# A decoder trunk on eight cores: the opening's second weight block later, outputs by three engines, weights stored in blocks

## The diff under test

The weights are rearranged on the host so that each block of 256 columns (512 for `w_branch_out`) is contiguous for each partition, 16 KB of fp32. In the opening both blocks go through the same staging view, the second one is loaded behind tile 1 of x, and its casts and matmuls come after chunks 0 and 1 of tiles 0 and 1. Half of the scaled x comes from ScalarE instead of a quarter. Near the end a side load is issued right behind its main load. In `out_part` four of the sixteen chunks go through ScalarE (column) and GpSimd (factor).

```diff
+    w_in = nc.dram_tensor("w_in", [DEPTH, IN_COLS // 256, 128, 4096], F32, kind="ExternalInput").ap()
+    w_bo = nc.dram_tensor("w_branch_out", [DEPTH, 3, 4, 128, 4096], F32, kind="ExternalInput").ap()
...
         def load_main(src2d, kch):
-            DMA("pool", ring[:, s, 0:kch, :], src2d.rearrange("(k p) c -> p k c", p=128), [], [r_ring[s]], f"ring{s}")
+            DMA("pool", ring[:, s, 0:kch, :], src2d.rearrange("p (k c) -> p k c", c=256), [], [r_ring[s]], f"ring{s}")
...
-                 for v in (yb[:, :, :], xn[:, 8:16, :])]
+                 for v in (yb[:, :, :],)] * 2
...
-                DMA("sp", stage[s][:, 8 * i:8 * i + 8, :], src[:, 8 * i:8 * i + 8, :], [], [r_w0[2 * s + i]], f"w{2 * s + i}")
+                DMA("sp", stage[s][:, 8 * i:8 * i + 8, :], src[:, 8 * i:8 * i + 8, :], [], [r_w0[2 * s + i]] + (r_yb if s else []), f"w{2 * s + i}")
...
         stage_load(0)
         x_load(0)
+        stage_cast(0, 0, "dve")
+        stage_cast(0, 1, "act")
+        x_load(1)
         stage_load(1)
-        x_load(1)
         x_load(2)
         DMA("sp", icnt[:, :], icnt_d, [], [r_icnt], "icnt")
-        stage_cast(0, 0, "dve")
-        stage_cast(0, 1, "act")
-        stage_cast(1, 0, "pool")
-        stage_cast(1, 1, "pool")
...
-                        [r_x[t][k // 4], r_par, r_rst[t], r_ring[1]] + r_rs + r_h[k], [r_xn[k]] if t == 2 else [])
+                        [r_x[t][k // 4], r_par, r_rst[t]] + r_rs + r_h[k], [r_xn[k]] if t == 2 else [])
+            def piece(t, i4, banks, sb):
+                lo, hi = XT[t]
+                q = i4 % 2
+                ACT(sqv[q], h[:, 4 * i4:4 * i4 + 4, lo:hi], AF.Square,
+                    [r_x[t][i4]] + [r for k in range(4 * i4, 4 * i4 + 4) for r in r_h[k]], [r_sqv[q]])
+                for k in range(4 * i4, 4 * i4 + 4):
+                    xg, src, reads = acc[:, k, lo:hi], h[:, k, lo:hi], [r_x[t][i4], r_par] + r_h[k]
+                    if k % 2:
+                        ACT(xg, src, AF.Copy, reads, [r_xgt[t][k]], scale=norm_col(l, k))
+                    else:
+                        TS(xg, src, norm_col(l, k), None, ALU.mult, None, reads, [r_xgt[t][k]])
+                    for c in range(2):
+                        gate_mm(c, t, k, banks + c)
+                for k in range(4 * i4, 4 * i4 + 4):
+                    MM(psa[:, sb, 0:362], ones[:, :], sqv[q][:, k % 4, :], (k == 0), (k == 15), [r_ones, r_sqv[q]], [r_bank[sb]])
+
+            def stat(t, sb):
+                lo, hi = XT[t]
                 ACT(rs[:, lo:hi], psa[:, sb, 0:362], AF.Ln, [r_bank[sb], r_par], [r_rst[t]], scale=1.0 / D, bias=pcol(C_RMS_EPS))
                 ACT(rs[:, lo:hi], rs[:, lo:hi], AF.Exp, [r_rst[t]], [r_rst[t]], scale=-0.5)
+
+            def late_pair(t, banks):
+                for c in (2, 3):
+                    for k in range(16):
+                        gate_mm(c, t, k, banks + c - 2)
+
+            for t in range(2):
+                for i4 in range(4):
+                    piece(t, i4, 2 * t, 6 + t)
+                    if t:
+                        xn_part(0, range(4 * i4, 4 * i4 + 4))
+                stat(t, 6 + t)
+                gate_raw(0, t, 2 * t)
+                gate_raw(1, t, 2 * t + 1)
+            stage_cast(1, 0, "pool")
+            stage_cast(1, 1, "pool")
+            late_pair(0, 4)
+            late_pair(1, 0)
+            for i4 in range(4):
+                piece(2, i4, 2, 6)
+                xn_part(1, range(4 * i4, 4 * i4 + 4))
+                if i4 % 2:
+                    for c in (2, 3):
+                        gate_raw(c, i4 // 2, (4, 0)[i4 // 2] + c - 2)
+            stat(2, 6)
+            late_pair(2, 4)
+            gate_raw(0, 2, 2)
+            gate_raw(1, 2, 3)
+            xn_part(2, range(8))
+            gate_raw(2, 2, 4)
+            xn_part(2, range(8, 16))
+            gate_raw(3, 2, 5)
...
-        t_slots = [(ring[:, load_main(w_pg[l][:, q * 256:(q + 1) * 256], 16), :, :], r_ring[q % 2]) for q in (4, 5)] + late
-        t_sides = [(side[:, load_side(w_pp[l][:, q * 256:(q + 1) * 256]), :, :], r_side[q % 2]) for q in (4, 5)] + late_side
+        for q in (4, 5):
+            t_slots.append((ring[:, load_main(w_pg[l, q], 16), :, :], r_ring[q % 2]))
+            t_sides.append((side[:, load_side(w_pp[l, q]), :, :], r_side[q % 2]))
...
-                S.op("dve", "scalar_tensor_tensor",
-                     dict(out=h[:, k, lo:lo + n], in0=h[:, k, lo:lo + n], scalar=pcol(32 + k), in1=rs[:, lo:lo + n], op0=ALU.mult, op1=ALU.mult),
-                     r_h[k] + [r_par, r_rst[ti]], [r_o[i]])
+                hk = h[:, k, lo:lo + n]
+                if k % 4 == 1:
+                    ACT(hk, hk, AF.Copy, r_h[k] + [r_par], [r_o[i]], scale=pcol(32 + k))
+                    S.op("pool", "tensor_tensor", dict(out=hk, in0=hk, in1=rs[:, lo:lo + n], op=ALU.mult), [r_rst[ti], r_o[i]], [r_o[i]])
+                else:
+                    STT(hk, hk, pcol(32 + k), rs[:, lo:lo + n], ALU.mult, ALU.mult, r_h[k] + [r_par, r_rst[ti]], [r_o[i]])
```

More of the change, by code:

```diff
@@ L165, in build_program @@
     icnt_d = nc.dram_tensor("icnt", [128, 64], F32, kind="ExternalInput").ap()
[L166 to L171, removed]
+    w_in = nc.dram_tensor("w_in", [DEPTH, IN_COLS // 256, 128, 4096], F32, kind="ExternalInput").ap()
+    pool_w = nc.dram_tensor("pool_w", [DEPTH, 4, 128, 512], F32, kind="ExternalInput").ap()
+    w_bo = nc.dram_tensor("w_branch_out", [DEPTH, 3, 4, 128, 4096], F32, kind="ExternalInput").ap()
+    w_o = nc.dram_tensor("w_o", [DEPTH, 8, 128, 4096], F32, kind="ExternalInput").ap()
+    w_pg = nc.dram_tensor("w_ple_gate", [DEPTH, 8, 128, 4096], F32, kind="ExternalInput").ap()
+    w_pp = nc.dram_tensor("w_ple_proj", [DEPTH, 8, 128, 512], F32, kind="ExternalInput").ap()
     h_keep = nc.dram_tensor("h_keep", [6 * 128, TL], F32, kind="Internal").ap()
@@ L291, in load_main512 @@
             state["ring"] ^= 1
-            dst = ring[:, s, :, :].rearrange("p (k a) c -> p k (a c)", a=2)
-            DMA("pool", dst, src2d.rearrange("(k p) c -> p k c", p=128), [], [r_ring[s]], f"ring{s}")
+            DMA("pool", ring[:, s, :, :], src2d.rearrange("p (k c) -> p k c", c=256), [], [r_ring[s]], f"ring{s}")
             return s
@@ L298, in load_side @@
             state["side"] ^= 1
-            DMA("pool", side[:, s, :, :], src2d.rearrange("(k p) c -> p k c", p=128), [], [r_side[s]], f"side{s}")
+            DMA("pool", side[:, s, :, :], src2d.rearrange("p (k c) -> p k c", c=256), [], [r_side[s]], f"side{s}")
             return s
@@ L319, in build_program @@
         stage = [v.rearrange("p a t -> p (a t)").bitcast(F32)[:, 0:4096].rearrange("p (k c) -> p k c", c=256)
-                 for v in (yb[:, :, :], xn[:, 8:16, :])]
+                 for v in (yb[:, :, :],)] * 2
         def stage_load(s):
-            src = w_in[0][:, 7 * E + s * 256: 7 * E + s * 256 + 256].rearrange("(k p) c -> p k c", p=128)
+            src = w_in[0][7 * E // 256 + s].rearrange("p (k c) -> p k c", c=256)
             for i in range(2):
-                DMA("sp", stage[s][:, 8 * i:8 * i + 8, :], src[:, 8 * i:8 * i + 8, :], [], [r_w0[2 * s + i]], f"w{2 * s + i}")
+                DMA("sp", stage[s][:, 8 * i:8 * i + 8, :], src[:, 8 * i:8 * i + 8, :], [], [r_w0[2 * s + i]] + (r_yb if s else []), f"w{2 * s + i}")
         def x_load(t):
@@ L334, in stage_cast @@
             dst, src = ring[:, s, 8 * i:8 * i + 8, :], stage[s][:, 8 * i:8 * i + 8, :]
-            reads = [r_w0[2 * s + i]] + (r_yb if s == 0 else r_xn[8:16])
+            reads = [r_w0[2 * s + i]] + r_yb
             if eng == "act":
@@ L409, in first_gates @@
             sqv = [v[:, 0:1448].rearrange("p (k n) -> p k n", k=4) for v in
-                   (Tt[:, 5, :].bitcast(BF16), pTs[:, :, :].rearrange("p a t -> p (a t)"), Tt[:, 3, :].bitcast(BF16))]
-            r_sqv = [r_Ta[5], r_p, r_Ta[3]]
+                   (Tt[:, 5, :].bitcast(BF16), pTs[:, :, :].rearrange("p a t -> p (a t)"))]
+            r_sqv = [r_Ta[5], r_p]
             def w(c, k):
@@ L464, in first_gates @@
-            xn_part(2, range(16))
-            for t in range(3):
-                gate_raw(3, t, 3 + t)
+            def late_pair(t, banks):
[10 more added lines that the diff above has]
+                gate_raw(1, t, 2 * t + 1)
@@ L525, in build_program @@
             LO = R_out.lo
-            gate_slots = [0, 1] if l == 0 else [load_main(wl[:, 7 * E + j * 256: 7 * E + j * 256 + 256], 16) for j in range(2)]
+            gate_slots = [0, 1] if l == 0 else [load_main(wl[(7 * E + j * 256) // 256], 16) for j in range(2)]
             (first_gates if l == 0 else next_gates)(l, gate_slots)
@@ L535, in merge_branch @@
                         c0 = 9216 + b * 2048 + d0c * 128
-                        slot = load_main(wl[:, c0:c0 + 256], 16)
+                        slot = load_main(wl[(c0) // 256], 16)
                         for jj in range(2):
@@ L542, in merge_branch @@
                             bg(3)
```

(47 more changed lines are left out.)

## What the kernel has to compute

```python
def hybrid_layer(h, p_i, ...):
    xn = rms_norm(h, norm_g)
    proj = xn @ w_in                                   # 2048 -> 15360
    a_in, a_b, a_c, a_z, b_in, b_z, c_val, c_gate, c_z, gates = split(proj)
    y_a = a_b * causal_dwconv3(a_c * a_in) * silu(a_z)
    y_b = grouped(pooled(b_in) - b_in, pool_w) * pool_scale * silu(b_z)
    v = layer_norm(causal_dwconv31(c_val * sigmoid(c_gate)) + conv_c_b)
    y_c = silu(v) * silu(c_z)
    merged = sum(sigmoid(gates[n]) * (y[n] @ w_branch_out[n]) for n in range(3))
    h = h + merged @ w_o
    return h + sigmoid(h @ w_ple_gate) * (p_i @ w_ple_proj)

def reference(x, p, ...):
    h = x
    for i in range(2):
        h = hybrid_layer(h, p[i], ...)
    return rms_norm(h, final_norm_g)
```

## Baseline

| what | value |
|---|---|
| median of 3 runs | 2669.84 us (2667.37 to 2671.61) |
| profiled execution, its own time | 2671.01 us |
| its span, slowest core (7) | 2669.5 us |
| spans of the cores | 2652.8 to 2669.5 us |
| TensorE busy | 2593.6 us, 97% |
| VectorE, ScalarE, GpSimd busy | 1368.5, 420.4, 215.1 us |
| GpSimd's DMA queue | 341632 packets, 186.72 MB, 56.7% of 16 engines |

### One profiled run, no edit

The page is one execution under the profiler, slowest core; times in us unless marked ns, Lnnn a source line. Parts: engine busy times, 40 slices in busy tenths (PEclk is TensorE's granted clock), DMA queues, the critical chain, the costliest instruction groups (busy, mean ns, idle before and its releaser), DMA issues.

```text
span 2669.5 us, 33834 instructions; the slowest of 8 cores (2652.8 to 2669.5 us)
## 1 busy us (share of the span) xinstructions
PE 2593.6 (97%) x15274; PEld 1483.2 (56%) x15274; DVE 1368.5 (51%) x1254; ACT 420.4 (16%) x433; POOL 215.1 (8%) x206
## 2 busy tenths in 40 slices
PE   4899999999999999999999999999999999999997
PEld 2566666666666666666666655544554444444435
DVE  4656767555764431312447767756467524222246
ACT  4100001101101321012340000101111023011123
POOL 0000000000000000001100000000100000000110
PEclk9999999999999999999999999999999999999999
DMA  7666666565656555557566665655565566556683
GB/s 202 64 69 75 75 69 79 69 76 68 74 79 88 71 90 79 73 70 94 69 109 73 79 74 72 77 79 79 70 79 81 80 79 97 79 79 79 82 101 127
DMA packets 361680, 220.75 MB, mean 83 GB/s; under 512 B 4288, under 2 KB 356544, under 8 KB 361536
## 3 DMA queue, kind: packets, MB, share of 16 engines
q0 software_dynamic: 341632, 186.72, 56.7%
q1 hardware_dynamic: 19904, 31.86, 3.8%
HBM read 393.55 MB, written 11.72 MB: 152 GB/s over the span
## 4 chain that ended last, share of the span: by engine, by line
PE 91%; DMA 4%; DVE 3%; SPq 1%; ACT 1%; issue 0%; POOL 0%; DVEq 0%; POOLq 0%; ACTq 0%
PE psa L134 91%; DMA ring<-w_in 3%; DVE Tt L134 1%; DVE h L134 1%; DMA xn<-w_in 1%; SPq L134 1%; DVE xn L134 0%; DVE yb L134 0%; DMA side<-w_ple_proj 0%; ACT Tt L134 0%; DVE acc L134 0%; ACT L134 0%; POOL ring L134 0%; ACT acc L134 0%; ACT yb L134 0%
## 5 line engine op out<-in xcount | busy, mean ns | idle before, releaser
L134 PE MATMUL psa<-xn,ring 128*128 128x352 bf16 (+7 forms) x11072 | 1866.6, 330 | 13.1 <-DMA ring<-w_in 8.7
L134 PEld LDWEIGHTS psa<-xn,ring 128*128 128x128 bf16 x11072 | 1076.9, 97 | 796.6 <-issue 19.0
L134 DVE SCALAR_TENSOR_TENSOR h<-h,par_s 128x1056 f32<-128x1056 bf16 (+1 forms) x480 | 624.0, 1300 | 13.0
L134 DVE TENSOR_TENSOR Tt<-psa,Tt 128x1056 f32<-128x1056 f32 (+6 forms) x160 | 172.3, 1078 | 639.8 <-PE psa L134 595.7
L134 ACT ACTIVATE Tt<-psa 128x1056 f32<-128x1056 f32 (+8 forms) x232 | 226.9, 978 | 1664.8 <-PE psa L134 1635.5
L134 PE MATMUL psa<-yb,ring 128*128 128x352 bf16 (+1 forms) x1920 | 343.4, 339 | 0.0
L134 PE MATMUL psa<-acc,ring 128*128 128x352 bf16 (+2 forms) x1664 | 292.9, 337 | 35.2 <-DVE acc L134 29.4
L134 PEld LDWEIGHTS psa<-yb,ring 128*128 128x128 bf16 x1920 | 186.5, 97 | 153.0
L134 POOL DMA_DIRECT2D ring<-w_in x118 | 135.1, 1145 | 1616.5 <-PE psa L134 1539.2
L134 PEld LDWEIGHTS psa<-acc,ring 128*128 128x128 bf16 x1664 | 160.6, 98 | 165.7 <-DVE acc L134 36.3
L134 DVE TENSOR_TENSOR Tt<-Tt 128x1056 f32<-128x1056 f32 (+7 forms) x82 | 102.5, 1250 | 119.6 <-ACT Tt L134 118.2
(11 more groups left out here) (53 smaller groups left out, 507.0 us busy)
## 6 DMA issues: line engine op xcount, KB each, us to landing
ring<-w_in POOLq DMA_DIRECT2D x118, 1024.0 KB, 11.9
ring<-w_branch_out POOLq DMA_DIRECT2D x24, 1024.0 KB, 9.3
ring<-w_o POOLq DMA_DIRECT2D x16, 1024.0 KB, 9.9
ring<-w_ple_gate POOLq DMA_DIRECT2D x14, 1024.0 KB, 10.4
h<-xT SPq DMA_DIRECT2D x12, 724.0 KB, 13.2
outT<-h SPq DMA_DIRECT2D x8, 512.0 KB, 4.4
outT<-h SPq DMA_DIRECT2D x16, 256.0 KB, 2.2
h<-xT SPq DMA_DIRECT2D x6, 543.0 KB, 7.3
```

Of the source, the lines that this page charges most:

```text
L134: ins = getattr(eng, o.meth)(**o.kw)
```

## A guess before measuring

The prediction took TensorE, busy for 97% of the span, to bound the kernel. Opening 8, near the end 5 and tail 2 us summed to 15 us, hence 2655 us, range 2642 to 2666.

## On the chip

The edit saved 0.63% of the run time.

The kernel after took 2652.19 us (median of 5), before 2669.84 us; the ratio is 0.9937 with an interval of 0.9921 to 0.9952. The profiled execution took 2653.48 us, the span of its slowest core (6) is 2651.8 us, and the cores lie between 2643.4 and 2651.8 us.

What follows compares the result with a forecast made beforehand.

Steps and rivals of the forecast that it cites:

- the term for the opening: Opening: first block's slot comes free near 65 us, its refill takes 13 us, the body starts near 78 us: 8 us won.
- the middle: Body: a weight block lands in about 11.9 us, its 96 matmuls take roughly 15 us, so shorter loads save no time.
- the end: Near the end: the 6.36 us wait for side weights goes, some 2 us return at the next block: 4 to 5 us.
- the tail's 2 us: Last outputs: VectorE's twelve take 4.8 us instead of sixteen's 6.42 us, and the tile before sheds four: about 2 us.
- The way to slower: Opening: second block lands late behind tile 1's input, opening ends some 5 us later, about 2677 us; slower given 0.06.

## Looking back

### Why the prediction held, and where its reasons did not

**The main cause is the layout.** With the weights in blocks and everything else as before, the kernel took 2653.9 us against 2667.4 us on the same chip, 13.5 us, where the whole change gave 17.7 us. The prediction said that the long runs can't shorten the body, since a block lands in 11.9 us and its matmuls take 15 us, and gave them only 3 us of the opening's refill. Its sum of 15 us was close to the measured 17.7 us, but that is partly luck: the term for the opening came out right for a wrong reason, the middle gave 3.0 us that were put at nothing, the end gave more than forecast, and the tail's 2 us did not come.

**Opening: 8 us forecast, 8.2 us measured, by luck.** The prediction reasoned that the new order frees the first slot near 65 us and that its refill then takes 13 us. On the slowest core after the change the slot came free at 67.9 us and the refill took 10 us: two errors of 3 us that cancel. The order alone, on the old layout, took 2667.0 us against 2667.4 us (medians); over the cores the slot came free at 69.1 to 73.9 us and the body began at 79.0 to 86.7 us, no earlier than with the old order on the same chip (66.3 to 72.2 us and 77.6 to 85.6 us). The step that failed is the wait for the second block's cast: 5.58 us before, it did not go but became 7.49 us, since that block now lands behind tile 1's input and both casts, 3.85 us, run after it.

What moved the opening is the loads. In every trace with the old order the slot came free 30.4 to 31.5 us after GpSimd had cast the second block. With the weights in blocks and the old order this cast ended at 32.65 us instead of 38.77 us and the slot came free at 64.0 us instead of 70.0 us (slowest cores); with long runs for the first two blocks only it came free at 63.3 to 65.1 us over the cores. With all weights in blocks the refill on the slowest core took some 11 us instead of 16 us as well, and the body began at 71.8 to 75.6 us over the cores in the old order. In the whole change the casts ended at 47.34 us and the slot came free 20.5 us later: beside the layout alone, the new order cut the way from the cast to the release by 11 us and delayed the cast by 15 us.

The timeline row that shows what the order itself does is the start of the body after the whole change:

```profile
78.44 56.75 PE L134 MATMUL psa<-xn,ring 128*128 128x362 bf16 x353 [5.78 <-DVE xn L134]
```

On this core (7) TensorE waits 5.78 us for VectorE's `xn` and no longer for a load: in the new order only 32 matmuls lie between the last sum of squares and the body, and VectorE normalizes tile 2 from 69.8 to 78.4 us on this core. On four of the eight cores this is the wait that opens the body.

The Trainium skill ("DMA: Bandwidth & Descriptors", Specifications) gives 512 B as the least transfer for full rate. These weights were read in runs of 1 KB and written in runs of 512 B, and still gained: over the cores the median landing fell from 9.0 to 11.9 us to 7.9 to 10.6 us, with 29056 packets in place of 341632. Here the measurement decides; whether the length of the runs, the number of packets or the spacing of the rows does it was not separated.

**Middle: 0 us forecast, 3.0 us measured.** The core that set the time before had four small waits for blocks, 2.4 us together, and it entered the body at a lowered clock after its wait of 6.32 us. Its first window in the body (us; busy us and instructions of TensorE, its weight loads, VectorE, ScalarE, GpSimd; granted clock, DMA share, GB/s):

```profile
86.18:98.00 11.82, 11.82 (x61) 6.80 (x62) 1.29 (x1) 0.00 (x0) 0.00 (x0) 0.79 0.63 71
```

That is 61 matmuls at a granted 0.79, where the slowest core with the layout alone, after a wait of 1.75 us, ran 80 in 12.00 us at 1.00. With the layout alone the small waits are gone too, and the middle takes 2485.8 us on every core instead of 2485.8 to 2491.5 us. A median landing time below the time of a block's matmuls says little about the slowest loads of the slowest core. After the whole change the middle still takes 2487.2 to 2488.6 us: TensorE idles 3 to 6 us ahead of the body in the new order, and the clock falls (a granted 0.77 in the first 12 us of the body on the slowest core).

**End: 4 to 5 us forecast, 7.0 us measured.** The mechanism was right: the side weights no longer stand behind a main block, and 2.00 us came back at the next block. The missing term is the clock. Before, TensorE came out of the wait of 6.36 us at the lower level, and after the change it doesn't (timeline of the kernel before, core 7: start, us, engine, line, operation, count):

```profile
2588.50 5.89 PE L134 MATMUL psa<-xn,ring 128*128 128x512 bf16 x16
2594.23 0.59 PE L134 MATMUL psa<-pTs,side 128*128 128x512 bf16 x2
2594.66 3.62 PE L134 MATMUL psa<-xn,ring 128*128 128x512 bf16 x16
```

The window of that stretch in the kernel before (columns as in the window above):

```profile
2588.50:2600.00 11.50, 11.50 (x44) 4.74 (x43) 4.42 (x7) 2.23 (x4) 0.00 (x0) 0.80 0.01 1
```

The window that answers to it in the kernel after, core 6:

```profile
2577.00:2588.00 11.00, 11.00 (x53) 4.98 (x51) 6.34 (x9) 3.84 (x8) 0.00 (x0) 1.00 0.00 0
```

The same 16 matmuls take 5.89 us after the wait and 3.62 us later, 2.3 us more; the granted clock was 0.80 (part of it at 1.2 GHz) in that stretch and 1.00 in the one of after. With the order of the side loads changed alone the kernel took 2660.8 us against 2667.4 us (ratio 0.9977, 0.9967 to 0.9987).

**Tail: 2 us forecast, 0.6 us lost.** The prediction divided: 16 outputs in 6.42 us, so 12 in 4.8 us. They took 6.37 us, in the whole change and with this part alone (2669.5 us against 2667.4 us; ratio 1.0023, 0.9996 to 1.0050). The last token tiles and outputs took 49.6 to 50.1 us over the cores before and 50.2 to 50.6 us after. The windows of the last outputs, while GpSimd runs and after it has stopped (slowest core of after; the same columns):

```profile
2642.28:2645.99 3.71, 0.00 (x0) 0.00 (x0) 3.71 (x6) 1.56 (x4) 3.27 (x4) 0.50 0.54 184
2645.99:2648.65 2.66, 0.00 (x0) 0.00 (x0) 2.66 (x7) 0.00 (x0) 0.00 (x1) 0.50 0.87 301
```

Beside GpSimd's four, six VectorE outputs fill 3.71 us, 0.62 us each (one more lies across the cut); the others need about 0.4 us, as all did before. What GpSimd took off, VectorE lost while it ran. The Trainium skill ("SBUF — State Buffer", Who interferes with whom) says that a VectorE instruction with two inputs in SBUF contends with a GpSimd instruction that reads SBUF; both kinds are such here, and the trace agrees in that VectorE is slower only while GpSimd works. That it is this port was not isolated.

**The way to slower.** The prediction priced an opening that ends 5 us later at 2677 us. That does not follow from its own terms: 5 us more than before is 2675 us, and with the 7 us that it forecast for the end and the tail some 2668 us. Its first step, a second block that lands late behind tile 1's input, did happen; the long runs made up for it.

**What stays open.** In the middle the new order costs 1.3 us or more: with the old order and all the other parts it took 2485.8 to 2485.9 us on every core. Whether the order costs time in the whole, as the later start of the body (72.8 to 78.5 us against 73.1 to 76.3 us) suggests, was not compared on one chip: with the old order and the rest the kernel took 2648.4 us where the kernel before took 2663.4 us.

### What to carry to other kernels

Before a reordering is priced, look at what is at the head of the DMA queue: here the second block, read in short runs, was cast some 6 us later, and in the old order the release of the slot followed that cast at a nearly fixed distance, so that a rearrangement on the host gave more than the new order of work. A wait of TensorE can cost more than its length: the next sixteen matmuls took 2.3 us longer after the wait of 6.36 us, 1.7 us longer after one of 2.79 us and no longer after one of 2.00 us, so price both parts from the rows that follow it. A share of VectorE's work that is moved to GpSimd should be counted as won only where the rows show that VectorE keeps its pace beside it.

### What the runs showed of the hardware

- Cores of one chip see different loads: in the kernel before, the median landing of a block was 9.0 us on core 2 and 11.9 us on core 7, and the body started between 76.6 and 86.4 us. The slowest core sets the time, and the slow cores had most to win: on core 0 the whole change moved the body's start from 76.6 to 77.9 us, later than before, while on core 7 it won 7.7 us.
- Twelve outputs of VectorE beside four of GpSimd took 6.37 us; sixteen without GpSimd took 6.42 us.
- After an idle 6.36 us, sixteen matmuls of 512 columns took 5.89 us instead of 3.62 us, at a granted clock of 0.80 over 11.5 us.
